# The opening of a two-layer transformer step joined to its first feed-forward stage

**Trace summary.** One profiled execution on the slowest core, in us unless ns is written; L12 is line 12 of the kernel. 1 busy time (PEld: TensorE's weight loads), 2 busy tenths in 40 slices (PEclk: granted clock), 3 DMA queues, 4 the chain that ended last, 5 costly groups with the idle time before them and its releaser, 6 DMA issues. The chain is left out here.

```text
span 2996.0 us, 47728 instructions
## 1 busy us (share of the span) xinstructions
PE 2794.8 (93%) x17282; PEld 2380.6 (79%) x17298; DVE 2028.2 (68%) x2938; ACT 1236.3 (41%) x2202; POOL 1153.2 (38%) x838
## 2 busy tenths in 40 slices
PE   6999999888898899999999999998888989999997
PEld 6999869755666789998799997795656667899975
DVE  6987364569774469984699864735897644898636
ACT  3444243454443344442454432434544432544323
POOL 2555621331122145547245563402401130655643
PEclk9999999999999999999999999999999999999999
DMA  4333442400123303334433334423001233133344
GB/s 111 98 89 99 141 160 69 151 1 1 71 73 125 123 21 99 91 91 141 159 95 87 95 106 146 144 62 141 1 18 54 95 133 99 46 95 96 100 140 144
DMA packets 239732, 285.53 MB, mean 95 GB/s; under 512 B 12448, under 2 KB 205520, under 8 KB 233440
## 3 DMA queue, kind: packets, MB, share of 16 engines
q1 hardware_dynamic: 232672, 220.61, 24.1%
q0 software_dynamic: 6912, 62.92, 5.7%
HBM read 279.33 MB, written 3.88 MB: 95 GB/s over the span
## 5 line engine op out<-in xcount | busy, mean ns | idle before, releaser
L165 DVE TENSOR_TENSOR wlo<-raw,whi 128x1024 fp32r<-128x1024 f32 (+3 forms) x208 | 316.8, 1524 | 361.7 <-ACT whi L157 360.9
L157 ACT ACTIVATE whi<-raw 128x1024 fp32r<-128x1024 f32 (+3 forms) x208 | 217.4, 1047 | 497.3 <-PE ps L174 459.7
L967 PE MATMUL ps<-xth,pwh 128*128 128x296 f32 x1280 | 381.9, 298 | 5.9 <-DVE u L817 5.8
L969 PE MATMUL ps<-xth,pwl 128*128 128x296 f32 x1280 | 382.1, 299 | 0.0
L968 PE MATMUL ps<-xtl,pwh 128*128 128x296 f32 x1280 | 381.4, 298 | 0.0
L172 PE MATMUL ps<-whi,hth 128*128 128x512 f32 (+1 forms) x880 | 350.7, 398 | 12.8 <-DVE wlo L165 12.7
L625 DVE TENSOR_TENSOR pwl<-raw,pwh 128x512 fp32r<-128x512 f32 x320 | 308.5, 966 | 77.7 <-ACT pwh L621 71.8
L174 PE MATMUL ps<-whi,htl 128*128 128x512 f32 (+1 forms) x880 | 346.9, 394 | 0.0
L173 PE MATMUL ps<-wlo,hth 128*128 128x512 f32 (+1 forms) x880 | 346.7, 394 | 0.0
L621 ACT ACTIVATE pwh<-raw 128x512 fp32r<-128x512 f32 x320 | 201.1, 630 | 200.4 <-PE ps L969 193.5
L899 POOL TENSOR_TENSOR wsum<-raw 128x512 f32<-128x512 f32 x80 | 113.5, 1418 | 414.3 <-DMA raw<-in_ffn_w_in 331.0
(11 more groups left out here) (468 smaller groups left out, 7172.2 us busy)
## 6 DMA issues: line engine op xcount, KB each, us to landing
raw<-in_ffn_w_in SPq DMA_DIRECT2D x176, 512.0 KB, 4.9
raw<-in_ffn_w_out SPq DMA_DIRECT2D x176, 512.0 KB, 3.2
raw<-in_w_o SPq DMA_DIRECT2D x16, 512.0 KB, 5.4
raw<-in_w_in SPq DMA_DIRECT2D x16, 507.0 KB, 3.9
gb<-in_ln_g SPq DMA_DIRECT2D x6, 512.0 KB, 5.7
gb<-in_ln_b SPq DMA_DIRECT2D x6, 512.0 KB, 6.8
raw<-in_w_in SPq DMA_DIRECT2D x8, 338.0 KB, 3.7
x<-in_x_prompt SPq DMA_DIRECT2D x1, 1536.0 KB, 11.4
```

What stands on the lines that cost most here:

```text
L157: e.activation(dst, T.raw[:, s, 0:width], ACT.Copy).then_inc(S.hi_done, 1)
L165: e.tensor_tensor(w_lo, T.raw[:, s, 0:width], w_hi.bitcast(F32), ALU.subtract).then_inc(S.split_done, 1)
L967: e.matmul(out, w_hi, block_b(0, q, k), start=k == 0 and q < 4, stop=False, skip_group_check=q >= 4)
L969: mm = e.matmul(out, w_lo, block_b(0, q, k), start=False, stop=k == K2 - 1, skip_group_check=q >= 4)
```

**Starting point.**

| what | us |
|---|---|
| time, median of 3 (2997.07 to 2999.02) | 2997.78 |
| the profiled execution's own time | 2997.74 |
| its span | 2996.0 |
| TensorE matmul busy | 2794.8 (93%) |
| VectorE busy | 2028.2 (68%) |
| ScalarE busy | 1236.3 (41%) |
| GpSimd busy | 1153.2 (38%) |

**Task.**

```python
def _swiglu(x, w_in, w_out):
    g, u = jnp.split(x @ w_in, 2, axis=-1)
    return (jax.nn.silu(g) * u) @ w_out
...
    xp = jnp.concatenate([meta, x_prompt], axis=1)
    xs = x_sample
...
    for l in range(DEPTH):
...
        xp = _layernorm(DEEPNORM_ALPHA * xp + 0.5 * _swiglu(xp, ffn1_w_in[l], ffn1_w_out[l]), ln1_g[l], ln1_b[l])
        xs = _layernorm(DEEPNORM_ALPHA * xs + 0.5 * _swiglu(xs, ffn1_w_in[l], ffn1_w_out[l]), ln1_g[l], ln1_b[l])
        mix_p, rows_dp, rows_mp = _mix_prompt(xp, mw)
        mix_s, rows_ds, rows_ms = _mix_sample(xs, cache_dsa[l], cache_mla[l], page_table, mw)
        xp = _layernorm(DEEPNORM_ALPHA * xp + mix_p, ln2_g[l], ln2_b[l])
...
        xp = _layernorm(DEEPNORM_ALPHA * xp + 0.5 * _swiglu(xp, ffn2_w_in[l], ffn2_w_out[l]), ln3_g[l], ln3_b[l])
```

**Modification.** The opening becomes a part of the first dense block; the separate block and its barrier go. x is loaded by tiles on five semaphores, between the weight blocks; pages and tables are loaded last. The transposes of tiles 0 and 1 come first, the others between the products, as in the later stages (`early` is now every stage's form). ScalarE copies each transposed tile twice, to `xth` and to `x32`. The tables and the page rows are made by GpSimd between its first two sets of weight sums, and `T.cin` lies at another place.

```diff
-def init_block(nc, T, S, x_prompt, x_sample, meta, consts, page_table, ahead):
...
-            e.wait_ge(S.x_in, 16 * nc_loads)
-            for t in range(TILES):
...
-    nc.all_engine_barrier(sems_to_clear=S.range)
+def init_stage(nc, T, S, L, W, nxt):
+    BANKS = (0, 4, 6, 0, 6)
+    OLD = {3: 0, 4: 2}
+    L.early_tiles = 2
+    def sync(e):
...
+        e.dma_start(T.x[0:N_META, 0, :], W["meta_tokens"]).then_inc(S.x_in0, 16)
+        e.dma_start(T.x[N_META:P, 0, :], x_prompt[0, 0:P - N_META, :]).then_inc(S.x_in0, 16)
+        tile(1)
+        nxt.load(e, 0)
+        tile(2)
+        nxt.load(e, 1)
+        tile(3)
+        e.dma_start(T.x[0:SAMPLE, 4, :], x_sample.rearrange("b t d -> (b t) d")).then_inc(S.x_in4, 16)
+        e.dma_start(T.x[SAMPLE:ROWS[4], 4, :], x_prompt[0, S0 - N_META:SEQ, :]).then_inc(S.x_in4, 16)
+        nxt.load(e, 2)
+        nxt.load(e, 3)
...
+    def tables(e):
+        e.wait_ge(S.const_in, 16)
...
+        e.wait_ge(S.pages_in, 16)
...
+    def turn(e, t):
+        e.wait_ge(x_in[t], 16 * X_LOADS[t])
+        if t in OLD:
+            e.wait_ge(L.x32_done, OLD[t] + 1)
+            e.wait_ge(L.xtl_done, OLD[t] + 1)
...
+    def tensor(e):
+        e.wait_ge(S.ident_done, 1)
+        turn(e, 0)
+        turn(e, 1)
+    def scalar(e):
+        def both(t):
+            e.wait_ge(L.xt_ps, t + 1)
+            e.activation(T.xth[:, :, cols(t)], tp(t), ACT.Copy).then_inc(L.xth_done, 1)
+            e.activation(T.x32[:, :, cols(t)], tp(t), ACT.Copy).then_inc(L.x32_done, 1)
+        both(0)
+        both(1)
+        nxt.hi(e, 0)
+        nxt.hi(e, 1)
+        both(2)
+        nxt.hi(e, 2)
+        nxt.hi(e, 3)
+        both(3)
+        both(4)
+    def vector(e):
...
+        low(0)
+        low(1)
+        nxt.lo(e, 0)
+        nxt.lo(e, 1)
+        low(2)
+        nxt.lo(e, 2)
+        nxt.lo(e, 3)
+        low(3)
+        nxt.sums(e, 0)
+        low(4)
...
         sums(0, 0, first=True)
+        if B == 0:
+            stage.tables(e)
         sums(0, 1)
...
-            e.tensor_tensor(T.x32[:, :, :], T.xth[:, :, :].bitcast(F32), T.xtl[:, :, :].bitcast(F32), ALU.add).then_inc(S.tpart_done, 1)
...
-            for u in range(2):
-                for up in range(2):
-                    plain(u, up)
+        for u in range(2):
+            e.wait_ge(S0_.xtl_done, S0_.early_tiles if u == 0 else 3)
+            e.wait_ge(S0_.x32_done, S0_.early_tiles if u == 0 else 3)
+            for up in range(2):
+                cols, out = early_parts(u, up)[0]
+                within = 4 if S0_.early_tiles == 2 and (u, up) == (1, 1) else None
+                piece(2 * u + up, cols, out, within).then_inc(S.early_ps, 1)
+                if 2 * u + up in turn_at:
+                    stage.turn(e, turn_at[2 * u + up])
+        e.wait_ge(S0_.xtl_done, 5)
+        e.wait_ge(S0_.x32_done, 5)
+        for u, up in ((0, 0), (0, 1), (1, 0), (1, 1)):
+            cols, out = early_parts(u, up)[1]
+            piece(2 * u + up, cols, out).then_inc(S.w_used, 1)
```

More of the change, by code:

```diff
@@ L523, in __init__ @@
         self.hi, self.lo, self.count, self.x32, self.sums = hi, lo, count, x32, sums
+        self.load = None
 class Stage:
@@ L536, in ffn_stage @@
     R0 = B // RAW
-    early = S0_ is not None
     stage = Stage()
@@ L569, in weight_hi @@
             e.wait_ge(S0_.kept_used, 2)
-        hi(e, B + n, n % RAW, R0, used=used, dst=T.ahi[:, AHEAD[n], :] if n in AHEAD else None)
+        hi(e, B + n, n % RAW, R0, first=B == 0, used=used, dst=T.ahi[:, AHEAD[n], :] if n in AHEAD else None)
     def weight_lo(e, n):
@@ L578, in source, with early_load @@
         return w_in[bass.ds(l, 1), :, bass.ds(up * D_FF + j * P, P)].rearrange("l (k p) c -> p (l k) c", p=P)
[L580 to L586, removed]
+    def early_load(e, n):
+        load(e, B + n, n, source(n // 2, n % 2), shape=(KD, P), first=B == 0)
+    stage.nxt.load = early_load
     def gone(n):
@@ L638, in t_hi @@
             e.wait_ge(S.w_used, B + 4)
-        elif t == 2 and early:
+        elif t == 2:
             e.wait_ge(S.w_used, B + 2)
@@ L644, in t_lo @@
         e.wait_ge(S.thi_done, T_ORDER.index(t) + 1)
-        if t == 0 and early:
+        if t == 0:
             e.wait_ge(S.w_used, B + 2)
@@ L672, in t_rest, with t_last @@
         t_sum(e, 2, slice(0, HALF)).then_inc(S.tsum_done, 1)
[L674 to L678, removed]
+    def t_last(e):
+        e.wait_ge(S.tsum_done, 3)
+        t_sum(e, 3, slice(0, HALF)).then_inc(S.tsum_done, 1)
     stage.nxt.sums = t_first
     def sync(e):
-        if early:
-            four(e, False)
+        if B:
+            for n in range(4):
+                early_load(e, n)
         def pair_load(i, u):
@@ L702, in scalar @@
     def scalar(e):
[L703 to L707, removed]
         def silu_early(u):
-            if u == 0:
+            if u == 0 and B:
                 e.wait_ge(S0_.x_done, TILES)
                 e.wait_ge(S0_.x_v_done, 2)
-            else:
+            elif u:
                 e.wait_ge(S.hmul_done, 1)
@@ L754, in body @@
                     gate(i, u, 1)
[L756 to L781, removed]
+        t_hi(e, 1)
+        for q in range(2):
+            pair_hi(e, 0, 0, q, first=True)
+        silu_early(0)
+        t_hi(e, 0)
+        pair_hi(e, 0, 0, 2, first=True)
+        t_hi(e, 2)
+        for q in (3, 4):
+            pair_hi(e, 0, 0, q, first=True)
+        silu_early(1)
+        pair_hi(e, 0, 0, 5, first=True)
+        t_hi(e, 3)
+        pair_hi(e, 0, 0, 6, first=True)
         with e.Fori(0, PAIRS // 2 - 1) as i:
@@ L789, in vector @@
     def vector(e):
[L790 to L795, removed]
         def hmul_early(u):
@@ L848, in body @@
                 lo(e, B + N1 + 1, 1)
[L850 to L866, removed]
-            e.tensor_tensor(T.x32[:, :, :], T.xth[:, :, :].bitcast(F32), T.xtl[:, :, :].bitcast(F32), ALU.add).then_inc(S.tpart_done, 1)
[L868 to L880, removed]
+        t_rest(e)
+        t_lo(e, 1)
+        for q in range(2):
+            pair_lo(e, 0, 0, q)
+        t_last(e)
+        hmul_early(0)
+        t_lo(e, 0)
+        pair_lo(e, 0, 0, 2)
+        t_lo(e, 2)
+        for q in (3, 4):
+            pair_lo(e, 0, 0, q)
+        hmul_early(1)
+        pair_lo(e, 0, 0, 5)
+        t_lo(e, 3)
+        pair_lo(e, 0, 0, 6)
         with e.Fori(0, PAIRS // 2 - 1) as i:
@@ L937, in piece @@
             return mm
[L939 to L952, removed]
         def pair(i, u, first=False):
@@ L970, in pair @@
                 mm.then_inc(S.prod_done, 1)
-        if early:
-            turn_at = {0: 2, 2: 3} if S0_.early_tiles == 2 else {1: 3, 2: 4}
-            for u in range(2):
-                e.wait_ge(S0_.xtl_done, S0_.early_tiles if u == 0 else 3)
-                e.wait_ge(S0_.x32_done, S0_.early_tiles if u == 0 else 3)
-                for up in range(2):
[L978 to L990, removed]
-                    plain(u, up)
+        turn_at = {0: 2, 2: 3} if S0_.early_tiles == 2 else {1: 3, 2: 4}
+        for u in range(2):
[12 more added lines that the diff above has]
+            piece(2 * u + up, cols, out).then_inc(S.w_used, 1)
         for u in range(2):
@@ L1040, in constants @@
     return c
-INIT_SEMS = ["x_in", "const_in", "casts", "pages_in", "ident_zero", "ident_done", "index_step", "xt_ps", "xth_done", "xtl_done"]
-def init_block(nc, T, S, x_prompt, x_sample, meta, consts, page_table, ahead):
[L1050 to L1069, removed]
-            e.wait_ge(S.ident_zero, 1)
-            e.affine_select(out=T.ident[:, :], in_=T.ident[:, :], compare_op=ALU.not_equal, fill=1.0,
-                            base=0, pattern=[[-1, P]], channel_multiplier=1).then_inc(S.ident_done, 1)
-            e.wait_ge(S.const_in, 16)
-            e.wait_ge(S.ident_done, 1)
-            c = T.cin
-            e.tensor_copy(T.identb[:, :], T.ident[:, :])
-            e.tensor_copy(T.rope[:, :, :].rearrange("p t c -> p (t c)"), c[:, C_ROPE:C_DELTA])
-            e.tensor_copy(T.qdelta[:, :], c[:, C_DELTA:C_TRI8])
-            e.tensor_copy(T.tri8[:, :], c[:, C_TRI8:C_TRI])
-            e.tensor_copy(T.q16[:, :], c[:, C_Q16:C_END])
-            e.tensor_copy(T.tri8b[:, :], c[:, C_TRI8:C_TRI])
-            e.tensor_copy(T.trib[:, :], c[:, C_TRI:C_SEL])
-            e.tensor_copy(T.selb[:, :, :].rearrange("p a c -> p (a c)"), c[:, C_SEL:C_PAGE]).then_inc(S.casts, 1)
-        @block.tensor
-        def _(e):
-            e.wait_ge(S.ident_done, 1)
-            e.wait_ge(S.x_in, 16 * nc_loads)
-            for t in range(TILES):
-                r = ROWS[t]
-                if t >= 4:
-                    e.wait_ge(S.xtl_done, t - 3)
-                for k in range(KD):
-                    mm = e.transpose(T.ps[:, 2 * (t % 4) + k // 4, (k % 4) * P:(k % 4) * P + r],
-                                     T.x[0:r, t, k * P:(k + 1) * P], T.ident[0:r, 0:r])
-                mm.then_inc(S.xt_ps, 1)
-        def tp(t):
-            b = 2 * (t % 4)
```

(120 more changed lines are left out.)

**Forecast.** The prediction took a serial opening, then TensorE, to bound the kernel where the change acts. Direct products ending 13.5 us earlier, less 1 us for VectorE's closer-packed work, gave 12.5 us net: 2985.3 us, range 2981.5 to 2991.0.

**After the run.** New time over old: 0.9971, so close to no change.

| | before | after |
|---|---|---|
| time, us, median | 2996.7 (15 runs, 2992.81 to 3004.31) | 2988.61 (15 runs, 2981.84 to 2993.8) |
| ratio to before, 95% interval | | 0.9971 [0.9963, 0.9979] |
| span of the profiled execution | 2996.0 | 2988.2 |
| first product of a weight block starts | 30.27 | 13.78 |
| first product of the first pair starts | 59.53 | 51.06 |

What follows compares the result with a forecast made beforehand.

Steps and rivals of the forecast that it cites:

- What bounds the stretch: First 60 us: a serial opening to 30.27 us, then TensorE nearly gapless; everything behind moves with the direct products' end.
- The start: Opening: x tiles 0 and 1 there at 8 to 10 us, first weights at 10 to 13, first product at about 16.5.
- The end of the direct products: Products of the first four weight blocks on TensorE: end near 45.5 us instead of near 59, 13.5 us earlier.
- the sum: Direct products' end: start about 16.5, 25.7 us of products, 1 to 2 low clock, 1.5 to 2.5 waiting; near 45.5.
- 1.5 to 2.5 us of waiting: TensorE among the direct products: time added for waiting on the third and fourth weights.
- 1 to 2 allowed in all: TensorE among the direct products: 1 to 2 us added for the low clock.
- The sum's 25.7 us for the 192 products: TensorE, first four weight blocks: same number of product columns remains, about 25.7 us at full clock, 0.134 us per product.
- landing at 19 to 22 us: Third and fourth weights in the opening: transfers land at 19 to 22 us, blocks are split by 25.
- VectorE ahead of the first pairs: Before the first pairs: VectorE loses a 5.1 us addition, but its remaining work is packed closer; 1 us taken off.
- GpSimd's tables: Between two sets of GpSimd's sums: some 5 us, with slack, since the second pair is needed only near 57 us.
- The net: Whole kernel: net gain 12.5 us, time 2985.3 us; chance 0.93 for faster by over 0.2%.
- the other side: Opening: low clock in first pieces and late VectorE cost TensorE 14 us more, time 2999 us; no separate chance given.

**Why the prediction was right in direction and range, and too large in size.**

The main cause of the gain is that products of the first weight blocks start on the first two tiles of x: at 13.8 us in place of 30.3. With the joined block kept, but x loaded, transposed and split whole before any product, the kernel took 3001.15 us, 1.0008 [0.9997, 1.0018] of before, and the first addition on the first pair's results came at 65.3 us, against 65.7 before and 58.7 with the change. The missing barrier and the page rows taken off VectorE are therefore not what pays by themselves: without the early start the first pair begins 1.8 us earlier than before, and 1.4 of it is lost again before that first addition.

The early start needs the second part of the change, the loads of tables and pages put behind x. With these loads ahead of x again, and their work at the opening, products still start on the first tiles, but at 18.0 and 19.0 us, and the kernel took 1.0001 [0.9990, 1.0012] and 0.9983 [0.9974, 0.9992] of before in two sets, where the change took 0.9971 and 0.9966 [0.9953, 0.9979]. So half of the gain or more goes with them. In the traces they put the first addition at 60.3 and 62.9 us, against 58.7 and 55.5; that is 1.7 to 7.5 us between one execution and another, and where the whole time lost more, the rest is not explained.

- **What bounds the stretch.** The prediction said that the opening and then TensorE bound it and that all behind moves with the end of the direct products (those of the first four weight blocks). Apart from a wait for VectorE, told below, that held: the first of the later feed-forward products came 7.4 us earlier (289.7 to 282.3), the last 7.9 earlier (2980.7 to 2972.8).
- **The start.** Forecast 16.5 us, measured 13.8. Tiles 0 and 1 were to be there at 8 to 10 us; tile 0 was transposed from 5.4 us. That is the move of the table loads behind x, which the sum gave no term of its own: with them put ahead again tile 0 was transposed from 9.6 us and the first product started at 18.0, later than forecast.
- **The end of the direct products, the step that failed.** Forecast 45.5 us, 13.5 earlier than before; measured 51.1, 8.5 earlier (47.9 in a second execution). They take 37.3 us where they took 29.3. Of the 8.0 us given back, 2.9 are the transposes of three tiles (1.13, 1.03, 0.72), which now stand between the products and which the sum left out. Waits of 2.85 and 0.72 us make 2.6 more than the 1.0 of before; the sum had allowed 1.5 to 2.5 us of waiting, and it was 3.6. The low clock costs about 3.9 us (2.4 in the first piece, 5.25 us against 2.84 for the next like it, and 1.5 in the third, 5.82 against 4.29) where it cost 1.6 before: 2.3 more, with 1 to 2 allowed in all. That leaves 0.2. The sum's 25.7 us for the 192 products at the high clock was itself some 0.7 short: it took 83 products for the 11.1 us of a window that ends at 45.0 us, while those 83 run to 45.3, so that one takes 0.137 to 0.138 us and not 0.134. The stretch was forecast at 29.0 us and was 8.3 longer; the end missed by only 5.6 because the start came 2.7 early, and that is luck.
- **Why the third weight block was late.** The prediction had it landing at 19 to 22 us and laid the wait on the transfer. With its halves made ahead of tile 2 it was there by 16.0 us, and TensorE waited 0.52 us: the wait was the order of work. In the changed kernel ScalarE stood idle for 7.1 us until the transposes of tile 2, with the weights' halves behind them in its queue. The new order also took the low halves out of the way of GpSimd's sums, which have a part in the 2.85 us, as told below.
- **VectorE ahead of the first pairs.** 1 us was set aside for VectorE's work, packed closer; TensorE waited 1.5 us for VectorE inside the first pairs. The sign and the place were right. It does not hang on the early start: from the first product of the first pair to the first addition it is 7.6 us in every kernel with the joined block, the one that takes x whole among them, and 6.2 before.
- **GpSimd's tables.** They had slack, as forecast: done at 35 us, and the next sums then waited for VectorE, not for them. But GpSimd's weight sums beside VectorE made each of two subtractions of 1.2 us take 2.27; with the sums held until the weights were split they took 1.2, and TensorE's wait fell from 2.85 to 1.74 us. In a second execution of the changed kernel the wait was 1.74 as well, since there the first of the two subtractions came just ahead of GpSimd's sums.
- **The net.** Forecast 12.5 us and 2985.3; measured 8.7 us by the ratio 0.9971 [0.9963, 0.9979] and 2988.61, inside the range. The trace's sum: 16.5 earlier, less 8.0 given back, less 1.4 in the first pairs, 7.1. The two losses that the prediction named for the other side, the low clock in the first pieces and VectorE late for the first pairs, both came, at 2.3 and 1.4 us and not at 14.

What stays open is how much of the 8.7 us each part brings in the mean over many executions. The opening of the changed kernel varied by 3.2 us between two executions, and the part behind it, in the eight profiled, between 2689 and 2700 us, so that the gain of putting the weights' halves ahead of tile 2 (1.1 to 4.2 us in the trace) was not seen in the whole time, and holding GpSimd's sums lies within what the changed kernel itself shows. Whether the variants cost anything behind the opening stays open too.

**What to carry to other kernels.**

Starting the bound engine on the first tile is worth the serial opening that it hides, less what it puts between the engine's own instructions: count the transposes that move in, the waits, and the clock that idle stretches cost. In an in-order queue, work whose input is there should not stand behind work that waits for the engine one wants to feed. For a change of the first 60 us of 3000, read the lead at a marked instruction right behind it, in more than one execution, beside the whole time. And look at what is loaded ahead of the first tile: small loads in front of it held it up by 4 us here.

**What the runs showed of the hardware that was not expected.**

Two executions of the same kernel, with their first product within 0.1 us of each other (13.78 and 13.67), had their first addition at 58.66 and 55.47: a wait of 2.85 us was followed by a granted clock of 0.72 over the next 6.2 us, one of 1.74 us by none of that. In the other kernels with early products it was the same: after waits of 0.52, 1.74 and 1.74 us the next 24 products of 384 columns took 4.3 us, after one of 2.42 us 5.8. The Trainium skill says in "TensorE: Matmul & The Clock Gate", section "Part 1: The HAM clock gate (the "warmup" mystery)", that how many products run at the low level depends on the phase at which they meet the gate and differs between runs of one kernel; these two executions agree with it, as the first 24 products, all at the low level in the one, took 5.25 us and in the other 4.88, the last few of them at the high one.

A subtraction of 128x1024 values on VectorE took 1.2 us alone and 2.27 beside GpSimd's additions, and such an addition 1.28 us alone and 2.13 beside it. Moving 0.55 MB of tables from ahead of x to behind the weights brought the first tiles 4.2 us earlier, where about 2 were expected from the rates; ahead of x they held the second and third slices of 1.55 us to 65 and 119 GB/s, against 159 and 341.
